# V loads by twos between the blocks of P x, one PSUM bank for all heads' values, and an earlier order of convolution taps, in a decoder layer on eight cores

### Which function is being tuned?

```python
proj = x @ w_in                                   # q | k | v | glu columns
attn = softmax(q1 k1 / 8 + bias) - lam * softmax(q2 k2 / 8 + bias)   # causal, 8 heads, T5 bias
attn = rms_norm(attn @ v) * 0.2
conv = silu(layer_norm(depthwise_conv31(a * sigmoid(gate))))          # 1024 channels
x = layer_norm(alpha * x + concat(attn, conv) @ w_out)
q = x @ wq; s = q . sub_keys                      # 8 routing heads, 2 x 128 keys, top 16 of 16 x 16
x = layer_norm(alpha * x + sum_k gate_k * gelu(x . u[e_k]) * v[e_k])  # 128 experts per token
```

### Which lines change?

- The string of loads has the V loads by twos behind the second and third X load and four behind the last. `value_part` gives each V unit its head group and rows, so that a pair covers the P x blocks that are done.
- All heads' values accumulate in bank 7, 128 columns for two heads; PE first zeroes it with two 512-column products of a zero matrix.
- x1 and gb2 move to places of `hi` that fall free within P x. ACT issues x1 behind the eighth block of P x, gb2 behind the twelfth, gb1 behind the sixteenth. SP's load of gb2 at its end goes.
- The last piece of x_rest is issued ten loads earlier, ahead of the load of units G20 and G21.
- DVE's tasks: all remaining taps of the first half, the second half's input and four of its taps behind K7, ahead of `query_blocks(0)`; the other taps spread earlier; keys 6 and 7 are copied out by DVE behind K15 (own semaphore) instead of ACT. PE's `conv_sums` each one unit earlier; ACT's `keep_px` in three steps.

```diff
+LOADS = (... + "O" * 5 + "XOXVVXVVXVVVVOO" + "A" * 8 + "W" * 16)
+def value_part(n):
+    return n // 2 % 2, n // 4 * 2 + n % 2
-PV_BANKS = (6, 7, 0, 1)
+PV_BANK = 7
+LAST_REST = ("G", 20)
...
+    x1T = place("x1T", [P, KT, OWN], F32, HI)[0]
+    x1 = place("x1", [P, D], F32, HI + 2 * UK * CB * 4)[0]
+    gb2, e_ = place("gb2", [P, 2, HALF], F32, HI + 4 * UK * CB * 4)[0::2]
...
+            def load_rest(i):
+                if i < len(PARTS) - 1:
+                    load_x(i, x_rest, x_restT, rest_in)
             def load_window(u):
+                window_parts(u, lambda i: load_x(i, x_tail, x_tailT, tail_in), load_rest)
+                if unit(u) == LAST_REST:
+                    load_x(len(PARTS) - 1, x_rest, x_restT, rest_in)
-            sp.wait_ge(unit_used, UNITS)
-            sp.dma_start(gb2[:, :, :], gb_second).then_inc(gb2_in, 16)
...
             def load_residual():
-                act.wait_ge(unit_used, at("V", 0))
+                act.wait_ge(unit_used, at("X", 3) + 1)
                 act.dma_start(x1[0:OWN, :], x_own).then_inc(own_in, 16)
+            def load_last_norm():
+                act.wait_ge(unit_used, at("X", 5) + 1)
+                act.dma_start(gb2[:, :, :], gb_second).then_inc(gb2_in, 16)
...
+            then("K", 15, conv_mean)
             then("K", 15, exps, 5)
+            then("K", 15, conv_squares)
             then("X", 1, keep_map, 4)
-            then("X", 1, conv_mean)
-            then("X", 1, conv_squares)
-            then("X", 1, keep_keys, 15, range(6, 8))
             then("X", 1, conv_deviation)
...
-                then("X", 5 if n < 4 else 7, keep_px, n)
+                then("X", min(n // 4 * 2 + 3, 7), keep_px, n)
...
+                if b == 0 and r == 0:
+                    pe.wait_ge(alpha_ok, 1)
+                    for half in range(2):
+                        nc.tensor.matmul(psum[half * OWN:(half + 1) * OWN, PV_BANK, :], alpha_id[:, OWN:P], pad_s[0:OWN, :],
+                                         start=True, stop=False)
...
-                        last = nc.tensor.matmul(psum[c % 2 * OWN:(c % 2 + 1) * OWN, PV_BANKS[h // 2], 0:P],
+                        last = nc.tensor.matmul(psum[c % 2 * OWN:(c % 2 + 1) * OWN, PV_BANK, h // 2 * P:(h // 2 + 1) * P],
...
-                pe.wait_ge(kT_ok, h + 1)
+                if h < 6:
+                    pe.wait_ge(kT_ok, h + 1)
+                else:
+                    pe.wait_ge(kT_late, h - 5)
...
+            then("K", 13, conv_sums, 0)
             then("K", 14, turn_maps, 4)
-            then("K", 14, conv_sums, 0)
+            then("K", 14, conv_sums, 1)
             then("K", 15, turn_maps, 5)
-            then("K", 15, conv_sums, 1)
...
+            def keep_late_keys():
+                dve.wait_ge(unit_used, at("K", 15) + 1)
+                for h in (6, 7):
+                    nc.vector.tensor_copy(kT[:, h, :], psum[:, K_BANKS[h % 4], :]).then_inc(kT_late, 1)
...
-            then("K", 7, conv_taps, 0, 16, 23)
-            then("K", 9, conv_taps, 0, 23, 31)
-            then("K", 9, glu_value, 1)
-            then("K", 9, query_blocks, 0)
-            then("K", 9, conv_taps, 1, 0, 2)
+            then("K", 7, conv_taps, 0, 16, 31)
+            then("K", 7, glu_value, 1)
+            then("K", 7, conv_taps, 1, 0, 4)
+            then("K", 7, query_blocks, 0)
+            then("K", 9, conv_taps, 1, 4, 7)
...
-            then("K", 15, conv_taps, 1, 30, 31)
-            then("K", 15, conv_sum)
+            then("K", 15, conv_taps, 1, 27, 31)
+            then("K", 15, conv_sum)
             then("K", 15, map_weights, 4)
...
+            then("X", 1, map_low, 4)
+            then("X", 1, conv_scale)
+            then("X", 1, keep_late_keys)
             then("X", 1, map_low, 5)
```

More of the change, by code:

```diff
@@ L68 @@
 BLOCK_UNITS = KT // UK
-LOADS = ("KGGGGG" * 2 + "KGG" + "GQ" * 4 + "K" + "QQKQQKKK" + "O" * 5 + "XOXXX"
-         + "V" * 8 + "OO" + "A" * 8 + "W" * 16)
+LOADS = ("KGGGGG" * 2 + "KGG" + "GQ" * 4 + "K" + "QQKQQKKK" + "O" * 5 + "XOXVVXVVXVVVVOO" + "A" * 8 + "W" * 16)
 UNITS = len(LOADS) * LK // UK
+def value_part(n):
+    return n // 2 % 2, n // 4 * 2 + n % 2
 def at(kind, n):
@@ L267, in layer @@
     raw_low = [place(f"raw_low{n}", [P, LK, CB], F32R, home)[0] for n, home in enumerate(homes)]
[L269 to L272, removed]
+    x1T = place("x1T", [P, KT, OWN], F32, HI)[0]
+    x1 = place("x1", [P, D], F32, HI + 2 * UK * CB * 4)[0]
+    gb2, e_ = place("gb2", [P, 2, HALF], F32, HI + 4 * UK * CB * 4)[0::2]
+    assert e_ <= HI_END and wide_before(at("X", 2)) % HI_SLOTS == 2 and wide_before(at("X", 4)) % HI_SLOTS == 4
     keysT, LATER = place("keysT", [P, 2 * PH, NK], F32, PX + SLOT_BYTES)[0::2]
@@ L673, in head_squares @@
                 for i in range(HEADS // 2):
-                    nc.scalar.activation(sq_junk[:, i, :], psum[:, PV_BANKS[i], 0:P], ACT.Square,
+                    nc.scalar.activation(sq_junk[:, i, :], psum[:, PV_BANK, i * P:(i + 1) * P], ACT.Square,
                                          accum_out=ms[:, i:i + 1]).then_inc(ms_ok, 1)
@@ L794, in _ @@
             for n in range(KT):
-                then("X", 5 if n < 4 else 7, keep_px, n)
-            then("V", 0, load_residual)
-            then("V", 0, load_first_norm)
+                then("X", min(n // 4 * 2 + 3, 7), keep_px, n)
+                if n == 7:
+                    then("X", 7, load_residual)
+                if n == 11:
+                    then("X", 7, load_last_norm)
+            then("X", 7, load_first_norm)
             then("V", 15, head_squares)
@@ L924, in value_unit @@
                         h = 4 * b + c
-                        last = nc.tensor.matmul(psum[c % 2 * OWN:(c % 2 + 1) * OWN, PV_BANKS[h // 2], 0:P],
+                        last = nc.tensor.matmul(psum[c % 2 * OWN:(c % 2 + 1) * OWN, PV_BANK, h // 2 * P:(h // 2 + 1) * P],
                                                 pxT[:, kt, h * OWN:(h + 1) * OWN], w[:, kk, c * P:(c + 1) * P],
-                                                start=(kt == 0), stop=(kt == KT - 1))
+                                                start=False, stop=(kt == KT - 1 and h >= HEADS - 2))
                 last.then_inc(unit_used, 1)
@@ L1436, in _ @@
             then("G", 31, conv_taps, 0, 12, 16)
-            then("K", 7, conv_taps, 0, 16, 23)
-            then("K", 9, conv_taps, 0, 23, 31)
-            then("K", 9, glu_value, 1)
-            then("K", 9, query_blocks, 0)
-            then("K", 9, conv_taps, 1, 0, 2)
+            then("K", 7, conv_taps, 0, 16, 31)
[3 more added lines that the diff above has]
+            then("K", 9, conv_taps, 1, 4, 7)
             then("K", 11, softmax_start, 0)
-            then("K", 11, conv_taps, 1, 2, 8)
+            then("K", 11, conv_taps, 1, 7, 12)
             then("K", 11, map_weights, 0)
             then("K", 11, softmax_start, 1)
-            then("K", 11, conv_taps, 1, 8, 14)
+            then("K", 11, conv_taps, 1, 12, 18)
             then("K", 13, query_blocks, 1)
@@ L1450, in _ @@
             then("K", 13, softmax_start, 2)
-            then("K", 13, conv_taps, 1, 14, 19)
+            then("K", 13, conv_taps, 1, 18, 23)
             then("K", 13, map_weights, 2)
@@ L1454, in _ @@
             then("K", 13, softmax_start, 3)
-            then("K", 15, conv_taps, 1, 19, 24)
+            then("K", 15, conv_taps, 1, 23, 27)
             then("K", 15, map_weights, 3)
@@ L1462, in _ @@
             then("K", 15, softmax_start, 5)
-            then("K", 15, conv_taps, 1, 30, 31)
-            then("K", 15, conv_sum)
+            then("K", 15, conv_centre)
             then("K", 15, map_weights, 5)
-            then("K", 15, map_low, 4)
-            then("K", 15, conv_centre)
             then("K", 15, conv_square_sum)
-            then("K", 15, conv_scale)
+            then("X", 1, map_low, 4)
+            then("X", 1, conv_scale)
+            then("X", 1, keep_late_keys)
             then("X", 1, map_low, 5)
```

13 lines of the change are left out of this document (5 added, 8 removed).

### Where does the old version spend its time?

How to read it: one execution, slowest core, us unless ns; L and a number is a source line. 1 busy time by engine, 2 the same in 40 slices (tenths; PEclk the granted TensorE clock), 3 DMA queues, 4 the chain that set the end, 5 groups by cost and what they waited for, 6 DMA issues and landing times.

```text
span 741.6 us, 6068 instructions; the slowest of 8 cores (732.6 to 741.6 us)
## 1 busy us (share of the span) xinstructions
PE 542.6 (73%) x2174; PEld 269.9 (36%) x2174; DVE 372.9 (50%) x672; ACT 142.7 (19%) x252; POOL 205.1 (28%) x276
## 2 busy tenths in 40 slices
PE   7999979899799999985876545554555555455554
PEld 6677646578268863532221111111111111111112
DVE  3668883997440002454375753844444444444443
ACT  4566343422542111120101010100000000000001
POOL 1001960483000000126225253343333333323301
PEclk9999989999899988886675585557655575666577
DMA  8999897469697399999999999999999999999993
GB/s 246 328 330 309 265 342 239 118 213 287 230 315 271 129 283 342 341 346 340 323 344 342 342 341 325 343 340 341 345 330 333 344 342 333 336 336 343 342 329 131
DMA packets 33518, 225.44 MB, mean 304 GB/s; under 512 B 3912, under 2 KB 4936, under 8 KB 7120
## 3 DMA queue, kind: packets, MB, share of 16 engines
q0 software_dynamic: 18432, 134.23, 53.1%
q1 hardware_dynamic: 12912, 85.20, 34.7%
q10 hardware_dynamic: 2144, 5.62, 3.5%
HBM read 224.49 MB, written 0.54 MB: 303 GB/s over the span
## 4 chain that ended last, share of the span: by engine, by line
DMA 48%; PE 36%; DVE 6%; issue 6%; ACT 2%; POOL 1%; POOLq 0%; DVEq 0%; ACTq 0%
DMA raw<-peer_u,idx 40%; PE psum L881 7%; PE psum L845 7%; PE psum L907 6%; PE psum L858 5%; DMA raw<-weights 4%; DMA raw<-peer_v,idx 3%; PE psum L871 3%; PE psum L1003 2%; PE psum L925 2%; POOL raw L521 1%; DVE junk L1410 1%; PE psum L980 1%; PE psum L990 1%; DVE raw_low L1136 1%
## 5 line engine op out<-in xcount | busy, mean ns | idle before, releaser
L1105 PE MATMUL psum<-raw,spread 128*64 128x512 f32 x512 | 206.1, 952 | 158.3 <-DMA raw<-peer_v,idx 134.8
L1410 DVE SCALAR_TENSOR_TENSOR junk<-raw,x 128x2048 f32<-128x2048 f32 x64 | 146.7, 2292 | 177.5 <-DMA raw<-peer_u,idx 177.5
L1105 PEld LDWEIGHTS psum<-raw,spread 128*64 128x64 f32 x512 | 50.2, 193 | 313.4 <-DVE spread L1419 177.8
L521 POOL DMA_INDIRECT raw<-peer_u,idx x64 | 61.3, 957 | 252.1 <-DVE junk L1410 221.4
L1136 DVE TENSOR_TENSOR raw_low<-raw,hi 128x1024 fp32r<-128x1024 f32 x56 | 69.7, 1283 | 45.1 <-ACT hi L578 45.0
L822 ACT ACTIVATE gelu<-dots 128x1 f32<-128x1 f32 x64 | 12.6, 202 | 345.7 <-DVE junk L1410 345.7
L521 POOL DMA_INDIRECT raw<-peer_v,idx x64 | 70.5, 1101 | 19.5 <-issue 19.2
L578 ACT ACTIVATE hi<-raw 128x1024 fp32r<-128x1024 f32 x56 | 56.8, 1055 | 45.3 <-DMA raw<-weights 36.6
L845 PE MATMUL psum<-actT,hi 128*128 128x512 f32 x128 | 43.3, 421 | 8.7 <-DVE raw_low L1136 5.1
L858 PE MATMUL psum<-actT,hi 128*128 128x512 f32 x128 | 41.9, 409 | 0.3 <-DVE raw_low L1136 0.3
L871 PE MATMUL psum<-hi,actT 128*94 128x512 f32 x128 | 40.0, 393 | 1.0 <-DVE raw_low L1136 1.0
(11 more groups left out here) (180 smaller groups left out, 604.0 us busy)
## 6 DMA issues: line engine op xcount, KB each, us to landing
raw<-weights SPq DMA_DIRECT2D x71, 1024.0 KB, 14.4
raw<-x_loads SPq DMA_DIRECT2D x4, 1024.0 KB, 11.0
x_rest<-x_restT SPq DMA_DIRECT2D x3, 832.0 KB, 16.9
bias_t<-bias_rows ACTq DMA_DIRECT2D x16, 128.0 KB, 7.0
raw<-weights SPq DMA_DIRECT2D x2, 512.0 KB, 8.8
gb<-gb_first ACTq DMA_DIRECT2D x1, 1024.0 KB, 19.3
keysT<-keys_t ACTq DMA_DIRECT2D x1, 1024.0 KB, 10.8
raw<-peer_u,idx POOLq DMA_INDIRECT x64, 22.2
```

The costliest lines, as they stand in the source:

```text
L521: nc.gpsimd.indirect_dma_start(row_buffer(slots[s]), None, table[0], bass.IndirectOffsetOnAxis(idx[:, j:j + 1], 0)).then_inc(arrived[s], 16)
L1105: last = nc.tensor.matmul(psum[h * OWN:(h + 1) * OWN, ACC[b], :], spread[:, j % SPREADS, :], row_buffer(v_slots[j % len(v_slots)])[:, (2 * ...
L1410: nc.vector.scalar_tensor_tensor(junk[:, j % 2, :], row_buffer(u_slots[s]), 1.0, x1[:, :], ALU.mult, ALU.mult, accum_out=dots[:, j:j + 1]) ...
```

### What were the times without the change?

| what | value |
|---|---|
| median of 3 runs | 743.79 us (743.36 to 768.36) |
| the profiled execution's own time | 743.36 us |
| its span on the slowest core (core 0) | 741.6 us, cores 732.6 to 741.6 us |
| PE busy | 542.6 us (73%) |
| DVE busy | 372.9 us (50%) |
| POOL busy | 205.1 us (28%) |
| ACT busy | 142.7 us (19%) |
| DMA | 225.44 MB, mean 304 GB/s |

### What happened to the run time?

The kernel now needs 3.0% less time.

| what | before | after |
|---|---|---|
| median of the runs | 745.89 us (743.36 to 768.36, 4 runs) | 722.95 us (722.40 to 723.25, 4 runs) |
| profiled execution, its longest span | 743.36, 741.6 (core 0) | 723.13, 721.3 (core 6) |
| PE, DVE, ACT, POOL busy | 542.6, 372.9, 142.7, 205.1 us | 521.6, 373.3, 141.1, 199.5 us |
| DMA | 225.44 MB, mean 304 GB/s | 225.44 MB, mean 313 GB/s |

The ratio of the times is 0.9703, 95% interval 0.9661 to 0.9745: about 22 us faster.

The account below looks back on a forecast made before the run. A PE-bound part up to 253 us, then a DMA-bound one set by bytes left. Fewer bytes (18.2) and earlier start (3.3) gave 21.5, less a 4.1 hole 17.4; 743.36 less that, plus 0.4: 726.4 us, range 718 to 736.

Parts of the forecast that it names:

- The bound: Whole kernel: PE-bound up to 253 us, DMA-bound behind; the bytes left when the full stretch begins set the end.
- The piece of x_rest: At K6: start 1.2 us sooner, and 2.95 more from PE keeping the full clock; bounds 0 and 6.8.
- DVE behind K7: At K8: PE waits for DVE's low part, there at 121.7 instead of 124.6, 2.9 us sooner; bounds 0 and 4.15.
- logits(0): At logits(0): the 2.03 us wait for query_blocks goes; together with the steps before, 4.9 us.
- conv_sums(0): Ahead of K14: PE waits 0.5 us for DVE's sum, which needs POOL's last tap; bounds 0 and 9.
- The O units: Ahead of P x: the 4.84 us wait goes, and the first 12 matmuls at kept clock gain 2.6.
- V and the one bank: V loads: instructions as many, zero products add 0.9 us, the last X load ends at 249.6.
- the rival of the one bank: At V: products into the same bank run one behind the other, V takes twice 15.35 us; 741.8 us, chance 0.03.
- Bytes: Behind the last empty DMA stretch: 18.2 us less is left, and it starts 3.3 sooner, 21.5 together.
- the hole: Ahead of the first gather: W's bytes end at 309.8, first bytes come at 313.9, DMA empty for 4.1 us.
- the rival without a hole: Ahead of the first gather: if no core has the low clock, no empty DMA; 722.3 us, chance 0.27.
- The lag of the gather: At the first gather: first bytes come 4.3 us after the issue.

Follow-up runs that it names:

- V behind P x: Changed kernel with all eight V loads behind the last X load again, early x1 and gb2 kept: 727.0 and 727.5 us.
- order alone: Changed kernel with all V loads behind the last X load and x1 and gb2 loaded as before the change: 733.6 to 734.1 us.
- taps later: Changed kernel with the first four taps of the second half behind K9 instead of K7: 723.2 to 726.1 us.
- the forced delay: Changed kernel with 52 more idle matmuls (12.2 us of PE) behind the first W unit: 736.2 to 739.3 us.
- the two kernels with the fill: Changed kernel, four taps behind K9, seven idle matmuls ahead of K6: 720.4 to 725.6 us; also with V by twos behind the first three X loads: 719.96 to 720.11.
- x1 and gb2 late: Changed kernel with x1 issued behind the last X unit and gb2 loaded by SP behind all units: 731.5 and 734.5 us.
- the kernel without the narrow load: Changed kernel with 1 MB of other rows on 128 partitions in place of gb1 on 64: 721.9 to 726.2 us.

### Why was the prediction right, and where a step was off?

- *The bound.* Right: what counts is the bytes behind the last gap and when the DMA resumes. V behind P x and order alone show it. Core by core it adds up as well: 17.6 us for the bytes that are gone and what the DMA resumes sooner (5.3 us on core 0, 0.5 to 2.7 on cores 1 to 6, 0.8 later on core 7) make 16.8 to 22.9 us, and the eight spans are 17.5 to 24.6 us shorter, each within 1.7 of its sum. The low clock of core 0 before the change isn't what was won: cores 5 and 6 had 1.00 and ended at 740.8 and 740.2.
- *The piece of x_rest.* K6 starts 1.96 us sooner (1.2 predicted). That the clock would hold over 2.7 us of idling was wrong on core 0: after waits of 2.32 to 2.60 us cores 0, 2, 4 and 6 show the half clock (0.50 on core 4 from 106 to 108); cores 1, 3, 5 and 7 waited 1.71 to 2.04 and keep 1.00. K6 and K7 together took 14.3 us on core 0 before and 13.2 after, so 1.1 came of the 2.95.
- *DVE behind K7.* 2.9 predicted, 3.06 measured on core 0, but that agreement is luck: there PE itself came to K6 1.96 us sooner and spent 1.1 less on K6 and K7, and at K8 it waits no longer than before (0.33), so DVE set no limit. On the other cores K8 starts 1.1 to 2.4 us sooner, on core 7 1.6 later. The limit on DVE was right where K6 ran at full clock: PE waits for it, as on core 5:
```profile
122.91 0.73 PE L872 MATMUL psum<-actT,hi 128*128 128x512 f32 x2 [2.21 <-DVE raw_low L1158]
```
  On this core alone the half clock came behind that wait instead (0.50 from 124 to 126).
- *logits(0).* 5.3 us sooner on core 0 (4.9). *conv_sums(0)*: no wait (0.5); POOL's last tap ended at 164.85, earlier than the 167.3 I took. *The O units*: the wait of 4.84 is gone and the first 12 matmuls take 2.80. P x starts 12.6 us sooner (11.9); on the other cores it is 8.0 to 11.7.
- *V and the one bank.* Zero products 1.01 us (0.9), V matmuls 57 ns where they took 60: the rival of the one bank falls. The last X load is used up at 249.05 (249.6).
- *Bytes.* From 255 on before the change, on core 0:
```profile
DMA packets 22257, 159.61 MB, mean 328 GB/s; under 512 B 2528, under 2 KB 2784, under 8 KB 2912
```
  From 250 on after it 153.82: 5.79 MB, 17.2 us at 337 GB/s (17.6 at the mean of 328). The term was 18.2, too big by the 1.1 that x1 was to cost for its 64 partitions; for gb1 that surcharge isn't there. The resumption came 5.3 us sooner on core 0, not 3.3.
- *The step that failed* is the hole: "first bytes at 313.9. The DMA is empty for 4.1 us." It took core 0's clock of 0.83 over into the changed kernel. No core has it there, the first gather is issued at 301.23 instead of 309.6, and the rival without a hole (722.3) is what came, 722.95. The mechanism was right and its condition was not met: where two cores have 0.81 (taps later) or the gather is held back (the forced delay) the hole is there. Its size was off too. With taps later core 0 issues at 309.55, just as predicted, and its hole is 1.75 us, not 4.1: W's bytes end at 310.8 (309.8 predicted) and the first gather's come at 312.55 (313.9).
- *Luck in the 722.3.* That sum was core 0's, whose span it would put at 720.1. Core 0 came in at 717.0, since the DMA resumed 5.3 us sooner on it, and its mean rate behind the gap was 329.4 GB/s for 328.2. The time is set by core 6, where the DMA resumed only 1.4 us sooner, at 721.3. The prediction has no term for the cores' differing.
- *The lag of the gather.* Issue to first bytes took 3.9 us on core 0 and 4.3 on core 6 (4.3 predicted), with the DMA full. The 4.3 was taken from such a place and put into a hole, where it doesn't hold: on the 19 cores of all profiles that have the DMA empty ahead of the gather the lag is 1.8 to 3.1 us, 3.0 on core 0 with taps later. The Trainium skill (DMA: Bandwidth & Descriptors, Specifications) has about 1 us; the trace doesn't agree.

What stays open: what decides whether pairs of cores fall to 0.81 behind P x. Up to the first gathers the two profiles of the changed kernel and those of the two kernels with the fill have none; the other nine variants have two to six such cores.

### What carries over to other kernels?

Where a kernel has a PE-bound part ahead of a DMA-bound one, count the bytes left behind the last gap: that gave the price of each load's place here, most often to within 2 us a core (3.9 off at the worst, with x1 and gb2 late), and the edits on the two sides of the gap added up. A load that is moved may be another one's cover, as x1 was for V by twos. And when the bytes are gone from behind the gap, the next wait is the first request of the following phase: look how long ahead of the last byte it is issued, as the forced delay and the run with taps later show.

### What did the runs show of the hardware?

- The clock of 0.81 comes to cores by twos: in the profile with the taps later cores 0 and 1 have it from 256, 6 and 7 from 272, 4 and 5 from 298, and 2 and 3 not at all. The Trainium skill (TensorE: Matmul & The Clock Gate, Part 1) tells of a limiter on a whole die; the traces here show it on pairs of cores, with the other pair of the die at 1.00.
- A nearly full DMA at a low rate need not be a loss. In the changed kernel 5 us at 185 GB/s, while a load onto 64 partitions was under way, were followed by 10 us at 406; over 25 us it was 332 GB/s, for 326 in the kernel without the narrow load.
- How soon a gather's first bytes come depends on what is in the DMA: 1.8 to 3.1 us after the issue on the 19 cores where it stood empty just ahead of them, 4.2 to 5.0 on the 46 where 0.5 MB or more of other transfers were still to come.
- The length of a wait alone doesn't tell whether PE comes back at half clock: in two profiles of the changed kernel it did ahead of K6 after 2.04, 2.30, 2.32, 2.42, 2.58 and 2.60 us, and did not after 1.71 to 2.11 on seven cores and 2.58, 2.60 and 2.61 on three. 1.8 us of idle matmuls in the wait kept 1.00 on all eight.
